# Combining the expert rows on VectorE alone, with the last row operations on GpSimd

### Which function is being tuned?

```python
def reference(...):
    ...
    gates = jnp.zeros((T, N_EXPERTS)).at[jnp.arange(T)[:, None], top_e].set(w)   # TOP_K = 8 per token
    h = jax.nn.silu(jnp.einsum('td,edf->tef', xb, w_gate)) * jnp.einsum('td,edf->tef', xb, w_up)
    routed = jnp.einsum('tef,efd->td', h * gb[:, :, None], w_down)
    y = routed + shared
    x = _layernorm(DEEPNORM_ALPHA * x + (1.0 + g2[:, None]) * y, ln2_g[l], ln2_b[l])
    return x                                     # (1, 512, 1024) f32
```

### What was edited?

TensorE's part in the combination is gone, and with it ScalarE's diagonals. VectorE adds all eight pieces of a tile to `acc`, each with a wait of its own for its gather. The buffers are three groups of eight, and the gathers of the fourth tile wait until the first tile is summed. The multiply and the add with the layer norm's weight and bias are on GpSimd for the first three tiles, after its gathers in its program; those of the last tile stay on VectorE.

```diff
-        NB = UNROLL * 6
-        ON_DVE = 2
-        ON_PE = EK - ON_DVE
-        DIAGS = 12
+        YB = UNROLL * 6 // EK
...
+            for t in range(NT):
+                if t >= YB:
+                    pool.wait_ge(yg_used, t - YB + 1)
+                for k in range(EK):
+                    pool.indirect_dma_start(out=yg[t % YB][:, k, :], out_offset=None, in_=y_d[0:T * EK, :],
+                                            in_offset=bass.IndirectOffsetOnAxis(ap=slot8i[:, t * EK + k:t * EK + k + 1], axis=0),
+                                            bounds_check=last, oob_is_err=False).then_inc(yg_loaded[t % YB][k], 16)
+
+            pool.wait_ge(ln_loaded, 64)
+            for t in range(NT - 1):
+                pool.wait_ge(normed, t + 1)
+                pool.tensor_tensor(acc[:, t, :], acc[:, t, :], lnrow[:, 0, :], ALU.mult).then_inc(row_half, 1)
+                pool.wait_ge(row_half, t + 1)
+                pool.tensor_tensor(x1[:, t, :], acc[:, t, :], lnrow[:, 1, :], ALU.add).then_inc(row_out, 1)
...
-            diagonals(0)
-            diagonals(1)
...
-            for t in range(NT):
-                if t >= 2:
-                    pe.wait_ge(tile_taken, t - 1)
-                for k in range(ON_DVE, EK):
-                    m, d = t * EK + k, t * ON_PE + k - ON_DVE
-                    pe.wait_ge(diag_ready, d + 1)
-                    pair_loaded(pe, m)
-                    for half in range(2):
-                        mm = pe.matmul(ps[2 * (t % 2) + half][:], diag[:, d % DIAGS, :],
-                                       yg[:, m % NB, half * 512:half * 512 + 512], start=(k == ON_DVE), stop=(k == EK - 1))
-                    mm.then_inc(yg_summed, 1)
...
-                for k in range(ON_DVE):
-                    m = t * EK + k
-                    pair_loaded(dve, m)
-                    ins = dve.scalar_tensor_tensor(out=r, in0=yg[:, m % NB, :], scalar=gate8[:, m:m + 1], in1=r,
+                for k in range(EK):
+                    dve.wait_ge(yg_loaded[t % YB][k], 16 * (t // YB + 1))
+                    ins = dve.scalar_tensor_tensor(out=r, in0=yg[t % YB][:, k, :],
+                                                   scalar=gate8[:, t * EK + k:t * EK + k + 1], in1=r,
                                                    op0=ALU.mult, op1=ALU.add)
...
-                step(dve.tensor_tensor(r[:, 0:512], r[:, 0:512], ps[2 * (t % 2)][:], ALU.add))
-                dve.tensor_tensor(r[:, 512:1024], r[:, 512:1024], ps[2 * (t % 2) + 1][:], ALU.add).then_inc(tile_taken, 1)
...
-                if t >= 1:
-                    dve.wait_ge(normed, t)
-                    seq(dve.tensor_tensor(acc[:, t - 1, :], acc[:, t - 1, :], lnrow[:, 0, :], ALU.mult))
-                    dve.tensor_tensor(x1[:, t - 1, :], acc[:, t - 1, :], lnrow[:, 1, :], ALU.add).then_inc(row_out, 1)
```

More of the change, by code:

```diff
@@ L381, in build @@
         y_stored = sem("y_stored")
[L383 to L387, removed]
+        yg_loaded = [[sem(f"yg_loaded{i}_{k}") for k in range(EK)] for i in range(YB)]
+        yg_used = sem("yg_used")
         scale_ready = sem("scale_ready")
         normed = sem("normed")
+        row_half = sem("row_half")
         row_out = sem("row_out")
@@ L397, in build @@
         base_i = sb("base_i", [1, MAXPASS * NE], I32)
[L398 to L403, removed]
+        yg = [wx[:].rearrange("p a b d -> p (a b) d")[:, EK * i:EK * (i + 1), :] for i in range(YB)]
         wg_v = w_gate[0].rearrange("e (p j) n -> e p (j n)", j=KD)
@@ L625, in act_tail @@
                     expert(i, u)
[L627 to L636, removed]
-            diagonals(0)
-            diagonals(1)
             for t in range(NT):
-                if t < NT - 2:
-                    diagonals(t + 2)
                 act.wait_ge(r_ready, NT + t + 1)
@@ L757, in pe_tail @@
             down(n_steps + (VIRT - 1), UNROLL - 1, UNROLL - 1, n_steps + 1)
-            pe.wait_ge(xt2_act, n_steps + 1)
-            pe.wait_ge(xt2_dve, n_steps + 1)
-            for t in range(NT):
-                if t >= 2:
-                    pe.wait_ge(tile_taken, t - 1)
-                for k in range(ON_DVE, EK):
-                    m, d = t * EK + k, t * ON_PE + k - ON_DVE
-                    pe.wait_ge(diag_ready, d + 1)
-                    pair_loaded(pe, m)
-                    for half in range(2):
-                        mm = pe.matmul(ps[2 * (t % 2) + half][:], diag[:, d % DIAGS, :],
-                                       yg[:, m % NB, half * 512:half * 512 + 512], start=(k == ON_DVE), stop=(k == EK - 1))
-                    mm.then_inc(yg_summed, 1)
         def dve_tail(dve, step):
@@ L957, in dve_tail @@
             dve.wait_ge(sum_ready, NT)
-            dve.wait_ge(ln_loaded, 64)
             for t in range(NT):
                 r, st = acc[:, t, :], stat[:, 16 * t:16 * t + 16]
-                for k in range(ON_DVE):
-                    m = t * EK + k
-                    pair_loaded(dve, m)
-                    ins = dve.scalar_tensor_tensor(out=r, in0=yg[:, m % NB, :], scalar=gate8[:, m:m + 1], in1=r,
+                for k in range(EK):
+                    dve.wait_ge(yg_loaded[t % YB][k], 16 * (t // YB + 1))
+                    ins = dve.scalar_tensor_tensor(out=r, in0=yg[t % YB][:, k, :],
+                                                   scalar=gate8[:, t * EK + k:t * EK + k + 1], in1=r,
                                                    op0=ALU.mult, op1=ALU.add)
-                    if k < ON_DVE - 1:
+                    if k < EK - 1:
                         seq(ins)
                     else:
-                        ins.then_inc(yg_added, 1)
-                if t >= 1:
-                    scales(t - 1)
-                dve.wait_ge(yg_added, t + 1)
-                dve.wait_ge(yg_summed, ON_PE * (t + 1))
-                step(dve.tensor_tensor(r[:, 0:512], r[:, 0:512], ps[2 * (t % 2)][:], ALU.add))
-                dve.tensor_tensor(r[:, 512:1024], r[:, 512:1024], ps[2 * (t % 2) + 1][:], ALU.add).then_inc(tile_taken, 1)
-                dve.wait_ge(tile_taken, t + 1)
-                step.wait()
+                        ins.then_inc(yg_used, 1)
+                    if k == 1 and t >= 1:
+                        scales(t - 1)
+                dve.wait_ge(yg_used, t + 1)
                 step(dve.bn_stats(st[:, 0:6], r[:, 0:512]))
@@ L981, in dve_tail @@
                 dve.tensor_scalar(st[:, 14:15], st[:, 13:14], 1e-5, None, ALU.add).then_inc(r_ready, 1)
-                if t >= 1:
-                    dve.wait_ge(normed, t)
-                    seq(dve.tensor_tensor(acc[:, t - 1, :], acc[:, t - 1, :], lnrow[:, 0, :], ALU.mult))
-                    dve.tensor_tensor(x1[:, t - 1, :], acc[:, t - 1, :], lnrow[:, 1, :], ALU.add).then_inc(row_out, 1)
             scales(NT - 1)
             dve.wait_ge(scale_ready, NT)
+            dve.wait_ge(ln_loaded, 64)
             seq(dve.tensor_scalar(r, r, st[:, 14:15], st[:, 13:14], ALU.mult, ALU.add))
```

### Where does the old version spend its time?

How to read it: one execution, slowest core, us unless ns; L and a number is a source line. 1 busy time by engine, 2 the same in 40 slices (tenths; PEclk the granted TensorE clock), 3 DMA queues, 4 the chain that set the end, 5 groups by cost and what they waited for, 6 DMA issues and landing times.

```text
span 1307.0 us, 16266 instructions
## 1 busy us (share of the span) xinstructions
PE 1211.8 (93%) x5786; PEld 910.6 (70%) x5786; DVE 729.2 (56%) x1180; ACT 360.8 (28%) x557; POOL 129.6 (10%) x129
## 2 busy tenths in 40 slices
PE   2899999987989988999999999999999999999676
PEld 2453446655544577888888888888888888888532
DVE  4567975755524754975555555555555555555327
ACT  0222312235540121322222222222222222222321
POOL 0000000000000000630000000000000000000072
PEclk9797999998999999999999999999999999999878
DMA  9990353116020243899999999999999999996195
GB/s 354 375 368 0 81 82 111 65 63 204 24 97 17 117 189 148 312 334 364 353 356 352 360 355 346 352 355 358 356 354 350 349 351 339 356 369 264 48 371 207
DMA packets 77528, 333.58 MB, mean 255 GB/s; under 512 B 14600, under 2 KB 16520, under 8 KB 52536
## 3 DMA queue, kind: packets, MB, share of 16 engines
q1 hardware_dynamic: 58104, 291.05, 61.1%
q0 software_dynamic: 14112, 33.58, 6.8%
q10 hardware_dynamic: 5280, 8.53, 2.0%
HBM read 310.56 MB, written 40.39 MB: 268 GB/s over the span
## 4 chain that ended last, share of the span: by engine, by line
PE 87%; DVE 5%; DMA 3%; ACT 2%; issue 1%; SPq 1%; ACTq 0%; POOL 0%; DVEq 0%; POOLq 0%
PE ps L657 35%; PE ps L680 14%; PE ps L1331 9%; PE ps L1339 5%; PE ps L1538 4%; PE ps L709 4%; PE ps L769 3%; PE ps L1402 2%; PE ps L1359 2%; PE ps L1508 1%; PE ps L666 1%; DMA ring<-in_w_ada 1%; DMA ring<-in_w_in 1%; PE ps L1489 1%; PE ps L1498 1%
## 5 line engine op out<-in xcount | busy, mean ns | idle before, releaser
L657 PE MATMUL ps<-wx,xT 128*128 128x256 f32 x2048 | 457.8, 382 | 1.7 <-DVE xT L916 0.8
L657 PEld LDWEIGHTS ps<-wx,xT 128*128 128x128 f32 x2048 | 383.9, 190 | 51.7 <-issue 2.1
L790 DVE TENSOR_TENSOR wd_lo<-wx,wd_hi 128x2048 fp32r<-128x2048 f32 x65 | 149.0, 2292 | 38.6 <-ACT wd_hi L569 36.6
L569 ACT ACTIVATE wd_hi<-wx 128x2048 fp32r<-128x2048 f32 x64 | 122.3, 1911 | 138.5 <-PE ps L680 138.5
L519 POOL DMA_INDIRECT xg<-u_rows,idx x66 | 65.8, 996 | 644.0 <-DVE idx L906 643.7
L680 PE MATMUL ps<-wd_hi,hT_hi 128*128 128x512 f32 x272 | 114.2, 420 | 10.9 <-DVE hT_lo L795 9.5
L578 ACT ACTIVATE hs<-ps 128x256 f32<-128x256 f32 x68 | 26.1, 384 | 353.9 <-PE ps L657 353.9
L1331 PE MATMUL ps<-uT,ring 128*128 128x512 f32 x272 | 119.7, 600 | 0.0
L924 DVE TENSOR_TENSOR yrow<-ps,vg 128x512 f32<-128x512 f32 x64 | 44.2, 691 | 134.4 <-PE ps L680 134.4
L784 DVE TENSOR_TENSOR hs<-hs,ps 128x256 f32<-128x256 f32 x68 | 28.6, 420 | 161.4 <-ACT hs L578 161.3
L680 PE MATMUL ps<-wd_hi,hT_lo 128*128 128x512 f32 x272 | 109.1, 401 | 0.0
(11 more groups left out here) (278 smaller groups left out, 1428.4 us busy)
## 6 DMA issues: line engine op xcount, KB each, us to landing
wx<-in_w_gate SPq DMA_DIRECT2D x64, 1024.0 KB, 8.5
wx<-in_w_up SPq DMA_DIRECT2D x64, 1024.0 KB, 11.8
wx<-in_w_down SPq DMA_DIRECT2D x64, 1024.0 KB, 7.9
expert_rows<-yrow SPq DMA_DIRECT2D x64, 512.0 KB, 7.5
ring<-in_w_ada SPq DMA_DIRECT2D x7, 2048.0 KB, 13.6
ring<-in_w_in SPq DMA_DIRECT2D x6, 2048.0 KB, 15.9
vg<-in_w_ada SPq DMA_DIRECT2D x2, 2048.0 KB, 13.2
fk<-in_w_ada SPq DMA_DIRECT2D x2, 2048.0 KB, 15.0
```

The source lines that it names most:

```text
L569: act.activation(wd_hi[:], flat_weights(s)[2], ACT.Copy).then_inc(wd_hi_ready, 1)
L657: mm = pe.matmul(ps[u % 2][:, k * ED:(k + 1) * ED], lhs(j), w[:, j, :], start=(j == 0), stop=(j == KD - 1))
L790: dve.tensor_tensor(wd_lo[s][:], w, wd_hi[:].bitcast(F32), ALU.subtract).then_inc(wd_ready, 1)
```

### How long did it take before?

| | |
|---|---|
| time, median of 3 runs | 1308.71 us (1301.7 to 1308.82) |
| the profiled execution: its time, its span | 1308.82 us, 1307.0 us |
| the page: busy share of TensorE, VectorE, ScalarE, GpSimd | 93%, 56%, 28%, 10% |
| 1240 to 1250 us: TensorE, VectorE, GpSimd busy; DMA share | 0.00, 2.57, 7.19 us; 0.71 |
| 1270 to 1280 us: the same | 10.00, 5.53, 7.57 us; 1.03 |
| 1290 to 1300 us: the same | 4.83, 7.71, 0.00 us; 0.13 |

### What was expected?

VectorE's adds, nearly tied with the gathers, gave a span of 1303.4 us; GpSimd's late row operations and possible holds raised it to 1305. With 1.7 us above the span the time was put at 1306.5 us, range 1301 to 1313.

### Did it help?

Slower: a run takes 0.85% more time than it did.

The time is 1315.59 us, the median of 20 runs (1308.33 to 1323.92), against 1305.24 us for the kernel before in 20 runs (1297.16 to 1310.39). The ratio is 1.0085, with a 95% interval of 1.0065 to 1.0103: the change costs about 11 us.

The account below looks back on a forecast made before the run.

Parts of the forecast that it names:

- The prediction's last sum: At the kernel's end: a span of 1305 us with the usual 1.7 us above it, given as 1306.5 us.
- TensorE's sums: In the last 66 us before the change: 96 matmuls hold the chain of waits for 43.93 us.
- VectorE alone, without the row operations: End stretch: VectorE's adds, statistics and closing work, row operations of earlier tiles moved away, give a span of 1303.4 us.
- The size of the multiply-add: Summing at the end: each of 32 multiply-adds takes 1281 ns, about 1.30 us with the gap, 41.6 us in all.
- the statistics: After each tile's eight adds on VectorE: 1.7 us per tile, the last ending near 1296.5 us.
- the last tile's closing operations: After the last statistics: about 0.3 us for the square root, then the same 6.6 us to the end.
- GpSimd's six row operations: After GpSimd's last gather at about 1283 us: 3.14 us each, ending near 1302, tile 2's store near 1305.
- its last variance and normalisation: VectorE's closing operations on the last tile: each may be held for 1 to 3 us by GpSimd.
- a neighbour: A VectorE operation on 8 columns that took 1.74 us, ending just as a GpSimd operation did (529.2).
- GpSimd at half pace: Rival at the end: six operations of 6.3 us beside busy VectorE end at 1321, time 1325 us; slower chance 0.07.
- The gathers: Last 66 us: gathers start 1.30 us apart, the eighth landing near 1256.0 us, nearly tying with VectorE's adds.

### Why was the prediction wrong?

The prediction was a small gain, to 1306.5 us from the 1308.71 us then known, with a range of 1301 to 1313 us and a chance of 0.89 for a change within 1%. The kernel became 0.85% slower, to 1315.59 us: still within 1%, but the other way, and 2.6 us above the range. The prediction's last sum has a slip that doesn't bear on this: a span of 1305 us and 1.7 us are 1306.7, and the two profiled executions show 1.8 us above the span.

**The main cause.** While GpSimd multiplies and adds 128x1024 rows, VectorE's multiply-adds, whose two inputs also lie in SBUF, take turns with it: five took 3.25 us instead of 1.30, and a scale operation of one column 1.98 us instead of 0.16. That is 11.6 us on the path that ends last. The time from the issue of the last store of the experts' rows to the end of the span was 70.1 us before and 80.1 us after. With the row operations put back on VectorE, the multiply-adds took 1283 ns on average, and that time fell to 73.9 us, although VectorE then had more to do. With the weight and bias of three tiles left out and six row operations on GpSimd for whose results no other engine waits, the slow ones returned and it was 82.3 us. With fills in their place, which read nothing, they stayed at 1285 ns. The Trainium skill (SBUF — State Buffer, Who interferes with whom) says that a VectorE instruction with two SBUF inputs contends with a GpSimd instruction that reads SBUF, and not with one that only writes it. The traces agree, with the 3.25 us beside the row operations and the 1285 ns beside the fills. The Trainium skill (SBUF — State Buffer, SBUF: two separate sides) says that whichever of the two starts first has the shared way for its whole instruction, while the other waits. The trace after the change agrees: the one multiply-add that started ahead of a row operation (1281.87 us, against 1282.01) took 1.28 us, and the row operation 3.33. With the unrelated row operations one case went otherwise: a multiply-add that started 0.51 us ahead of the first of them, while a gather was being issued, took 3.96 us, and that row operation its undisturbed 2.35. Why stays open.

**What held.** TensorE's sums bounded the end before. VectorE alone, without the row operations, was put at about 66.5 us from the last expert store to the end (a span of 1303.4), 3.6 us less than before; with the row operations left out, weight and bias with them, it measured 66.8 us. The size of the multiply-add (1.30 us), the statistics and the last tile's closing operations were right.

**The step that failed.** The prediction took GpSimd's six row operations as work beside VectorE, and charged VectorE 1 to 3 us for each of its last variance and normalisation. Neither was held: GpSimd had ended by then (1298.46 us). What was held were the multiply-adds of the last tile, which the prediction had priced at their undisturbed 1.30 us. The hint was in the trace of before: beside GpSimd's row operations in the expert loop a VectorE operation with two inputs of 128x512 took about 2.75 us, in each of four cases, where the one ahead of it, with the same output, took 0.69; that one began just ahead of GpSimd's next operation:

```profile
529.22 0.69 DVE L892 TENSOR_TENSOR rt<-akey,slot 128x512 f32<-128x512 f32 x1
529.24 2.91 POOL L545 TENSOR_TENSOR acc<-acc,fk 128x1024 f32<-128x1024 f32 x1
529.95 2.76 DVE L894 TENSOR_TENSOR rt<-rt,gates 128x512 f32<-128x512 f32 x1
```

The prediction cited a neighbour, an operation of 8 columns that took 1.74 us, and took it as a delay of single instructions at the end; it drew nothing from the trace for the multiply-adds.

**The rival that was named.** The way to a slower kernel was to be GpSimd at half pace. It went the other way: GpSimd's operations took 3.1 to 3.2 us on average, close to the 3.14 that was predicted, and VectorE's multiply-adds slowed to 40% of their pace. The 3.14 us probably held a share of waiting already: that row operation began during a VectorE operation with two inputs, and where nothing held it, one of the same shape took 2.35 us. The rival saw the shared limit, but on the wrong engine.

**A smaller miss.** The gathers came about 2 us later than assumed: the statistics of the third tile ended 49.1 us after the last expert store, not 47.1. With the 11.6 us that makes up the 13.6 us between the 66.5 us of VectorE's path as predicted and the 80.1 us measured. The issue of a gather by GpSimd took 1183 ns on average, not 1032. With no row operations behind the gathers it was 1078 ns. The row operations start only when the last gather has been issued, so that difference isn't their doing; why it varies stays open.

**Each half alone.** All adds on VectorE, with the row operations there too, cost 3.8 us by the traces (ratio 1.0027, 0.9996 to 1.0057); the row operations on GpSimd beside TensorE's sums cost nothing (1.0001, 0.9972 to 1.0030). Together they cost 11 us: with TensorE's sums gone, VectorE no longer had the waits in which the held operations had cost nothing.

### What carries over to other kernels?

Work handed to GpSimd isn't always free for VectorE: where both read two operands from SBUF, as here in rows of 128x1024, count their times as nearly a sum, not as the longer of the two. Look in the trace for a VectorE instruction that ends as a GpSimd one does, and compare it with the same shape elsewhere. Such a hand-over is free only where VectorE waits for something else anyway, as it did while TensorE made the sums; even there it gained nothing that could be measured (a ratio of 1.0001).

### What did the hardware show unexpectedly?

- The turns are close to a sum. Undisturbed, GpSimd's row operation took 2.35 us (in the kernel before with these operations moved) and a multiply-add 1.28; beside each other a pair took 3.28 us, only 0.35 us less than the sum.
- GpSimd's gather issues stretch too. In the timeline after, one that began during the first of two multiply-adds took 1.94 us, not 0.99:

```profile
1238.65 2.68 DVE L927 SCALAR_TENSOR_TENSOR acc<-wx,gate,acc 128x1024 f32<-128x1024 f32 x2 [0.97 <-DMA wx<-expert_rows,slot8i]
1238.85 1.94 POOL L549 DMA_INDIRECT wx<-expert_rows,slot8i  x1 [0.30 <-issue]
```

  Later issues that began less than 0.2 us ahead of a multiply-add's end took 1.01 or 1.02 us, so the issue seems to wait for the multiply-add under way. Why wasn't tested.
- Operations with one input weren't all free of this. The one of 8 columns in the expert loop ended with GpSimd's row operation in each of four cases (1.73 to 1.74 us), and beside the fills VectorE's normalisation of the last tile took 0.90 us, not 0.81, and one fill 1.39, not 0.96. So two inputs on each side explain the main loss, but not every operation that was held.
- In two runs the span ended 8.4 and 8.5 us after GpSimd's last instruction (the row operations moved in the kernel before, and the fills), though the last store, issued at 1304.65 and at 1300.05 us, needs about 2.6 us to land (by then 1307.3 and 1302.7). After the change GpSimd ends 9.8 us ahead of the span's end, so this does not set its time. What GpSimd does there stays open.
